# Own tokens loaded behind the shift and scale blocks, and three projection heads multiplied under the loads

## What was changed

The loads of the own six groups move behind the fourteenth w_ada block, and their normalising (squares, sums, root, inverse, product) moves out of the opening into the head loop, one group in each of its first six turns. The own groups are staged in the memory where the normalised result goes (hT gets the layout 6 groups x 16 chunks x 256 tokens) and in a few free places. For the four groups of the other half, VectorE adds the four squared quarters, so that TensorE sums a quarter of the columns. Three x heads of the other half instead of two are accumulated under the loads, from weights in places of their own. ScalarE scales two thirds of the own tokens, VectorE the last third; the first own product moves from turns 2 to 4 of the loop to turn 5, the second to turn 6.

```diff
-OPEN_MODS = (0, 1, 1, 1, 1, 1, 1, 1, 2, 2)
-LATE_MODS = (1, 2, 1, 1, 1, 1, 1, 0)
+OPEN_MODS = 4
+LATE_MODS = (0, 0, 0, 1, 1, 2, 2, 2)
...
-    hT = at(HT, [128, 16, NOWN], BF16, "hT")
+    hT = at(HT, [128, 6, 16, 256], BF16, "hT")
-    xso = [at(o_, [128, 16, 256], F32, "xso") for o_ in (X16, CH, GY)]
-    GROUPS = [(x_oth[i], hTo, i * 256) for i in range(4)] + [(x_own[i], hT, i * 256) for i in range(6)]
-
-    oxr = [at(r5 + 4096, [128, 1028], F32, "oxr"), at(CH + 14528, [128, 1028], F32, "oxr")]
+    rso = [at(SGU + 4128 + i * 1024, [128, 256], F32, "rso") for i in range(2)]
+    AST = X16 + 12288
+    sqo = [at(AST + 16384 + i * 4096, [128, 1024], F32, "sqo") for i in range(3)]
+    xso = [at(o_, [128, 16, 256], F32, "xso") for o_ in (HT, HT + 16384, HT + 32768, GY, HT, AST, HT + 16384, AST, HT + 32768, AST)]
...
@@ pe @@
+        for i_ in range(4):
+            b = open_bank(6, "ss", i_)
+            E.wait_ge(sq_added.h, sq_added.at(i_, 2))
+            for c in range(4):
+                i = E.matmul(ps(b, 256), lhsT=ones_f[:, :], rhs=sqo[0][:, c * 256:(c + 1) * 256], start=c == 0, stop=c == 3)
+            i.then_inc(bk.full[b], 1)
+            mod_block(*open_mods[i_])
+        for n in range(OPEN_MODS, 16):
+            mod_block(*open_mods[n])
+            x_progress(known_chunks(open_mods[:n]))
+        x_progress(16)
+        for h, b in enumerate((6, 0, 1)):
+            open_bank(b, "xo", h, 2)
+            product(b, lambda c: wx[h][:, c, :], lambda c: hTo[:, c, 1024:1026], 2).then_inc(bk.full[b], 1)
...
+        def own_sums(g):
+            b = open_bank(None, "ss", 4 + g)
             for k in range(4):
-                E.wait_ge(sq_done.h, sq_done.at(i_, k))
+                E.wait_ge(sq_done.h, sq_done.at(4 + g, k))
                 for c in range(4):
-                    i = E.matmul(ps(b, 256), lhsT=ones_f[:, :], rhs=sqo[k % 2][:, c * 256:(c + 1) * 256],
+                    i = E.matmul(ps(b, 256), lhsT=ones_f[:, :], rhs=sqo[(4 * g + k) % 3][:, c * 256:(c + 1) * 256],
                                  start=k + c == 0, stop=k * 4 + c == 15)
                 if k < 3:
-                    i.then_inc(sq_read.h, sq_read.up(i_, k))
+                    i.then_inc(sq_read.h, sq_read.up(g, k))
                 else:
                     i.then_inc(bk.full[b], 1)
...
+        oth_x(3)
         oth_te(0)
-        oth_x(2)
+        oth_x(4)
         oth_te(1)
-        oth_x(3)
+        oth_x(5)
         xw = None
         for h in range(8):
             if h + 2 < 8:
                 oth_te(h + 2)
-            if h + 4 < 8:
-                oth_x(h + 4)
-            if h == 2:
+            if h < 6:
+                own_sums(h)
+            if h + 6 < 8:
+                oth_x(h + 6)
+            if h == 5:
                 xw = take(("x", 0))
-                E.wait_ge(own_scaled.h, own_scaled.at(15))
-            if 2 <= h < 5:
-                b = own_tile("x", 0, h - 2, xw)
-            if h == 4:
+                for t in range(3):
+                    if t < 2:
+                        E.wait_ge(own_scaled.h, own_scaled.at(t, 15))
+                    else:
+                        E.wait_ge(last_scaled.h, last_scaled.at(15))
+                    b = own_tile("x", 0, t, xw)
                 leave_at_bank(("x", 0), b)
-            if h == 5:
-                own_tiles("x", 1)
             if h == 6:
                 own_gates(0, 0)
+                own_tiles("x", 1)
@@ act @@
+        def scale_own(t, lo, hi):
             for c in range(lo, hi):
                 if c == 0:
-                    E.wait_ge(xn_done.h, xn_done.at(9, 8))
-                if c % 2 == 0:
-                    E.wait_ge(s1_done.h, s1_done.at(c // 2))
-                    mb, mu = bk.of("mod", 0, c // 2)
+                    E.wait_ge(xn_done.h, xn_done.at(5 + 2 * t, 8))
+                    E.wait_ge(s1_done.h, s1_done.at(7))
+                    mb, mu = bk.of("mod", 0, 7)
                     E.wait_ge(bk.free[mb], mu)
-                h_ = hT[:, c, 0:512]
-                E.activation(out=h_, in_=h_, func=AF.Identity, scale=ec(s1, 0, c, 0), bias=ec(modT, 0, c, 0))
-                h_ = hT[:, c, 512:1536]
-                E.activation(out=h_, in_=h_, func=AF.Identity, scale=ec(s1, 0, c, 1),
-                             bias=ec(modT, 0, c, 1)).then_inc(own_scaled.h, own_scaled.up(c))
-
-        for i_ in range(10):
-            E.wait_ge(xso_in[i_ % 3], 16 * (i_ // 3 + 1))
+                e = 0 if t == 0 else 1
+                E.activation(out=own_h(c, t), in_=own_h(c, t), func=AF.Identity, scale=ec(s1, 0, c, e),
+                             bias=ec(modT, 0, c, e)).then_inc(own_scaled.h, own_scaled.up(t, c))
...
+        def squares(i_):
+            E.wait_ge(xso_in[i_], 16)
...
+        for i_ in range(4):
+            squares(i_)
+            root(i_)
...
+        oth_ev(2)
         oth_te(0)
-        oth_ev(2)
+        oth_ev(3)
         oth_te(1)
+        oth_ev(4)
         oth_sqrt(0)
-        scale_own(scaled, 16)
-        oth_ev(3)
         for h in range(8):
             if h + 2 < 8:
                 oth_te(h + 2)
+            if h == 0:
+                oth_ev(5)
+            if h < 6:
+                squares(4 + h)
             if h + 1 < 8:
                 oth_sqrt(h + 1)
-            if h + 4 < 8:
-                oth_ev(h + 4)
-            if 2 <= h < 5:
-                own_xt(0, h - 2)
+            if h < 6:
+                root(4 + h)
+            if h + 6 < 8:
+                oth_ev(h + 6)
+            if 2 <= h < 6:
+                scale_own(h // 2 - 1, h % 2 * 8, h % 2 * 8 + 8)
             if h == 5:
                 for t in range(3):
-                    own_xt(1, t)
+                    own_xt(0, t)
             if h == 6:
                 own_gates(0, 0)
             if h == 7:
+                for t in range(3):
+                    own_xt(1, t)
                 own_gates(0, 1)
@@ dve @@
+        def add_squares(i_):
+            for n, k in enumerate((1, 2, 3)):
+                E.wait_ge(sq_done.h, sq_done.at(i_, k))
+                if n:
+                    E.wait_ge(sq_added.h, sq_added.at(i_, n - 1))
+                E.tensor_tensor(out=sqo[0][:, :], in0=sqo[0][:, :], in1=sqo[(0, 1, 2, 1)[k]][:, :], op=ALU.add).then_inc(sq_added.h, sq_added.up(i_, n))
...
+        scaled = 0
+        for i_ in range(4):
+            add_squares(i_)
+            normalise(i_)
+            mod_add(*open_mods[i_])
+        E.wait_ge(xn_done.h, xn_done.at(3, 8))
+        for n in range(OPEN_MODS, 17):
+            scale_oth(scaled, known_chunks(open_mods[:n]))
+            scaled = known_chunks(open_mods[:n])
+            if n < 16:
+                mod_add(*open_mods[n])
+
+        def scale_last():
+            E.wait_ge(xn_done.h, xn_done.at(9, 8))
+            for c in range(16):
+                E.tensor_scalar(out=own_h(c, 2), in0=own_h(c, 2), scalar1=ec(s1, 0, c, 1), scalar2=ec(modT, 0, c, 1),
+                                op0=ALU.mult, op1=ALU.add).then_inc(last_scaled.h, last_scaled.up(c))
...
+            if h < 6:
+                normalise(4 + h)
+            if h == 5:
+                scale_last()
                 for b_ in (uxr, uxc[0], uxc[1]):
                     clear(b_, "uxr")
-            if h == 4:
+            if h == 6:
                 own_conv(0)
                 own_cast(0)
@@ pool @@
+            if key == ("ada", 0, 0):
+                wx_load(0)
+                wx_load(1)
+            if key == ("ada", 0, 1):
+                wx_load(2)
...
@@ sp @@
-        for i_ in range(10):
-            if i_ >= 3:
-                E.wait_ge(xn_done.h, xn_done.at(i_ - 3, 8))
-            E.dma_start(out=xso[i_ % 3][:, :, :].rearrange("p a b -> p (a b)"), in_=GROUPS[i_][0]).then_inc(xso_in[i_ % 3], 16)
+        def group(i_):
+            E.dma_start(out=xso[i_][:, :, :].rearrange("p a b -> p (a b)"), in_=GROUPS[i_][0]).then_inc(xso_in[i_], 16)
+
+        for i_ in range(4):
+            group(i_)
+        if ring:
+            n = ring.index["ada", 0, 6]
+            E.wait_ge(w_full[n % 16], 16 * (n // 16 + 1))
+        E.wait_ge(xn_done.h, xn_done.at(2, 8))
+        for i_ in (4, 5, 6, 8):
+            group(i_)
+        E.wait_ge(xn_done.h, xn_done.at(5, 8))
+        group(7)
+        E.wait_ge(xn_done.h, xn_done.at(7, 8))
+        group(9)
```

More of the change, by code:

```diff
@@ L35 @@
 ORD = (3, 4, 5, 6, 7, 0, 1, 2)
-OPEN_MODS = (0, 1, 1, 1, 1, 1, 1, 1, 2, 2)
-LATE_MODS = (1, 2, 1, 1, 1, 1, 1, 0)
+OPEN_MODS = 4
+LATE_MODS = (0, 0, 0, 1, 1, 2, 2, 2)
 V_FIRST = (range(0, 2), (2,), (3,), (4,), (5,))
-GOW_AFTER = (("ada", 2, 5), ("ada", 3, 3), ("ada", 3, 5), ("ada", 3, 7), ("ada", 4, 1), ("y", 6), ("y", 7))
+GOW_AFTER = (("x", 1), ("ada", 3, 3), ("ada", 3, 5), ("ada", 3, 7), ("ada", 4, 1), ("y", 6), ("y", 7))
 class Sig:
@@ L70, in __init__ @@
         self.count = 8
+        self.order = range(8)
     def rotate(self):
-        b = self.next
-        self.next = (b + 1) % self.count
+        b = self.order[self.next]
```

(124 more changed lines are left out.)

## The program it belongs to

```python
h = _rmsnorm(x, p['norm1_g']) * (1.0 + scale1) + shift1    # shift1, scale1: two of the six parts of silu(cond) @ w_ada + b_ada
proj = h @ p['w_in']
y_rg = proj[..., :D_RG]
x_rg = proj[..., D_RG:2 * D_RG]                            # 8 heads of 128 columns
uv = jax.nn.gelu(proj[..., 2 * D_RG:])
xc = _centred_dwconv(x_rg, p['conv_w'], p['conv_b'])
hf, hf_last = _rglru_dir(xc, h0[:, 0], ...)                # gates (sigmoid of a 128 x 128 product for each head), then a scan
hb, hb_last = _rglru_dir(xc, h0[:, 1], ..., True)          # the same from the other end
rg_out = jax.nn.gelu(y_rg) * (hf + hb)
mix = jnp.concatenate([rg_out, ch_out], axis=-1) @ p['w_out']
...
```

## Where the time went without the edit

| what | value |
|---|---|
| time, median of 3 runs | 2078.04 us (2077.49 to 2078.41) |
| the profiled execution | span 2074.4 us on the slowest core (2063.9 to 2074.4 us over the cores) |
| busy share of the span | PE 93%, DVE 66%, ACT 41% |
| first 49.8 us | PE 31.7 us busy, DVE 13.7, ACT 18.2, DMA share 0.95 |
| 49.8 to 184 us | PE 90.2 us busy, DVE 59.4, ACT 56.1, DMA share 0.95 |
| 304 to 480 us | PE 176.0 us busy, DVE 154.4, ACT 143.2, DMA share 0.61 |
| chain that ended last | PE 81%, DMA 8%, DVE 6%, issue 3%, ACT 2% |

### Profiler output for the unedited kernel

One profiled execution on the slowest core, in us unless ns is written; L12 is line 12 of the kernel. 1 busy time (PEld: TensorE's weight loads), 2 busy tenths in 40 slices (PEclk: granted clock), 3 DMA queues, 4 the chain that ended last, 5 costly groups with the idle time before them and its releaser, 6 DMA issues.

```text
span 2074.4 us, 37439 instructions; the slowest of 8 cores (2063.9 to 2074.4 us)
## 1 busy us (share of the span) xinstructions
PE 1934.6 (93%) x12674; PEld 1164.7 (56%) x12674; DVE 1375.0 (66%) x2267; ACT 846.0 (41%) x1463; POOL 127.0 (6%) x243
## 2 busy tenths in 40 slices
PE   6675979999999999899999999999998999999994
PEld 5552435556485556566666666665555666666653
DVE  2444887997702348797667667669876666666676
ACT  3326877887411122243342342444431432432431
POOL 0001100010001000000000000000000000000000
PEclk9886989999999999999999999999999999999997
DMA  9989585676838988466666666667788666666663
GB/s 231 253 189 166 101 146 95 122 127 114 177 63 147 216 191 189 90 122 114 113 120 117 112 118 121 112 129 157 139 177 184 123 112 115 120 115 113 120 120 124
DMA packets 55049, 286.01 MB, mean 138 GB/s; under 512 B 6352, under 2 KB 13648, under 8 KB 28496
## 3 DMA queue, kind: packets, MB, share of 16 engines
q0 software_dynamic: 34416, 224.15, 62.3%
q1 hardware_dynamic: 20448, 59.48, 8.5%
HBM read 488.85 MB, written 18.89 MB: 245 GB/s over the span
## 4 chain that ended last, share of the span: by engine, by line
PE 81%; DMA 8%; DVE 6%; issue 3%; ACT 2%; DVEq 0%; SPq 0%; ACTq 0%; POOL 0%; POOLq 0%
PE ps L786 49%; PE ps L541 12%; PE ps L775 8%; PE ps L672 4%; DMA w_ff<-w_ff 2%; PE ps L601 2%; DMA xso<-x_own 2%; DMA xso<-x_oth 1%; DMA w_ada<-w_ada 1%; PE ps L858 1%; PE ps L888 1%; DMA w_out<-w_out 1%; PE ps L663 1%; PE ps L559 1%; PE ps L589 1%
## 5 line engine op out<-in xcount | busy, mean ns | idle before, releaser
L1178 ACT ACTIVATE ps<-ps 128x384 f32<-128x384 f32 x366 | 173.9, 475 | 501.7 <-PE ps L786 501.4
L786 PE MATMUL ps<-h2T,w_ff 128*128 128x384 bf16 x1488 | 264.8, 327 | 8.0 <-ACT aT L1161 3.9
L786 PE MATMUL ps<-aT,w_ff 128*128 128x384 bf16 x1408 | 251.0, 327 | 8.0 <-DMA w_ff<-w_ff 8.0
L786 PEld LDWEIGHTS ps<-h2T,w_ff 128*128 128x128 bf16 x1488 | 145.3, 98 | 106.5 <-issue 11.5
L786 PEld LDWEIGHTS ps<-aT,w_ff 128*128 128x128 bf16 x1408 | 137.7, 98 | 100.9 <-issue 10.8
L1697 DVE SCALAR_TENSOR_TENSOR xA<-ps,modT,xA 128x384 f32<-128x384 f32 (+2 forms) x244 | 118.9, 509 | 99.5 <-PE ps L786 52.2
L786 PE MATMUL ps<-h2S,wS 128*128 128x384 bf16 x992 | 182.2, 327 | 0.4 <-DVE h2S L1616 0.4
L786 PE MATMUL ps<-aS,wS 128*128 128x384 bf16 x960 | 175.9, 326 | 0.0
L1161 ACT ACTIVATE aT<-ps 128x384 bf16<-128x384 f32 x256 | 124.4, 489 | 53.8 <-DVE ps L1665 29.5
L1672 DVE TENSOR_TENSOR ps<-ps,rest 128x384 f32<-128x384 f32 x124 | 69.8, 566 | 108.5 <-PE ps L786 72.2
L1839 POOL DMA_DIRECT2D w_ff<-w_ff x128 | 67.6, 528 | 1141.3 <-PE ps L786 1034.3
(11 more groups left out here) (188 smaller groups left out, 3037.2 us busy)
## 6 DMA issues: line engine op xcount, KB each, us to landing
w_ff<-w_ff POOLq DMA_DIRECT2D x128, 1024.0 KB, 8.4
w_ada<-w_ada POOLq DMA_DIRECT2D x48, 1024.0 KB, 13.7
w_out<-w_out POOLq DMA_DIRECT2D x16, 1024.0 KB, 13.2
xso<-x_own SPq DMA_DIRECT2D x6, 2048.0 KB, 19.7
xso<-x_oth SPq DMA_DIRECT2D x4, 2048.0 KB, 24.3
xA<-x_res SPq DMA_DIRECT2D x16, 384.0 KB, 18.8
xB<-x_res SPq DMA_DIRECT2D x16, 384.0 KB, 33.7
x1s<-xB SPq DMA_DIRECT2D x16, 384.0 KB, 3.6
```

What stands on the lines that cost most here:

```text
L786: i = E.matmul(ps(b, HALF), lhsT=aop(x, an)[:, k, :], rhs=bop(x, bn, k), start=first and k == 0, stop=k == 7, skip_group_check=not first)
L1178: i = E.activation(out=ps(b, HALF), in_=ps(bank_of(x, frm), HALF), func=AF.Identity)
```

## A guess before measuring

Loads bound the kernel up to the last shift block, then the head loop until TensorE is gapless: 40 us gained, 60 or more lost, gapless near 326 us, about 22 later; so 2100 us, 1.1% slower, range 2070 to 2124.

## On the chip

Run time went up by 4.4%.

The changed kernel takes 2174.89 us (median; 2167.59 to 2178.05) where the kernel before takes 2078.22: 1.0437 times as long, 95% interval 1.0387 to 1.0487. Some executions fall into a slower state, in which cores show a lower granted clock; the ratios here are of the fast executions alone, the medians of all.

What follows compares the result with a forecast made beforehand.

Steps and rivals of the forecast that it cites:

- All that counts is when TensorE starts to work without a gap: After about 304 us TensorE's work is unchanged, so the change is worth what it shifts that point.
- Each engine would have 130 to 140 us of work in the loop: From the last shift block on, TensorE, VectorE and ScalarE each have 130 to 140 us of work; ideal overlap only repays 40.
- the forecast's stage: The head loop, from the last shift block, at 184 us before the change, to about 304 us, where TensorE becomes gapless.
- The loop would take some 60 us more, by waits of ScalarE in each turn and a serial tail of about 40 us: In the head loop, imperfect overlap and a serial end add some 60 us, against 40 us gained in the opening.
- both kinds of wait: ScalarE waits each loop turn for the root's sum, and in the first two also for an x head queued behind it.
- The serial tail: At the loop's end, last root, normalising, scaling, own product, convolution and gates follow one another, about 40 us.
- The opening would end 35 to 40 us sooner: Six own groups' loads, 37 us, leave the opening and a third x head costs 3; end near 150 us, not 190.
- The other side, a higher clock for a busier TensorE: In the loop, a clock above 0.83 and almost full overlap end the stage near 296 us, kernel 2070; chance of faster 0.18.

## Looking back

### Why the prediction missed: the work was sized nearly right, the waiting far too small

The measured time is 2174.9 us where 2100 was forecast, with 2070 to 2124 as the range: slower, as forecast, but by 4.4% and not 1.1%.

The main cause: the change moves the squaring, summing and normalising of the own tokens out of the opening, where it ran under loads that were needed anyhow, into a head loop whose engines already had little slack. In the loop, which runs from the first gates (the products after the convolution of the first head) to the point from which TensorE works without a gap, it cost 100 us, and under the loads only 38. That is shown by putting the work back under the loads, with the scaling, the first own products and the load order that go with it, and keeping the rest of the change: the loop fell from 224.6 to 124.7 us, the opening grew by 38, and the kernel took 2113 us instead of 2175. So this explains 62 of the 97 us.

1. *All that counts is when TensorE starts to work without a gap.* Right: that point moved from 304.2 to 398.8 us, 94.6 us, and the time by 96.7.

2. *Each engine would have 130 to 140 us of work in the loop.* Nearly right: 132.5 us for TensorE, 140.6 for VectorE, 139.4 for ScalarE from the first gates on, and 148.7, 151.9 and 143.4 from the last shift block on, where the forecast's stage began. The six sums took 58 us and not 48, and VectorE's scaling of the last third of the own tokens, 5 us, was left out of the sum.

3. *The loop would take some 60 us more, by waits of ScalarE in each turn and a serial tail of about 40 us.* This is the step that failed. The mechanism was named and its size was not: the waits in the turns got no price of their own, and the loop took 117 us more, 107 before and 225 after (124 more counted from the last shift block). About 41 to 54 us of that are work added to each engine; the rest is waiting that the orders of the engines make. The five turns from the third to the last gates went from 61.5 to 115.1 us. In a turn of 24 us ScalarE worked 19 and stood still 4.6, in two waits for TensorE's sums; in each of the first two of the five it waited another 5.8 us for an x head's product queued behind the sums. The prediction named both kinds of wait, but not that they close a ring with the gates, which stand behind the sums on TensorE and so behind ScalarE's own scalings and gates. Moving the squares ahead of the gates in ScalarE's order, with no work changed, gave back 27.5 us of the five turns, 18 of them in the two with an x head, and took the kernel to 2142 us. Cutting the sums to a quarter (the means then cover a quarter of the features) gave back 22.8 us and left ScalarE busy 49.6 of 50 us. Taking 3.4 us of scaling out of ScalarE's turn made the turns that hold it 3.5 us shorter. So both are shown: waits that the order makes, and under them a floor of ScalarE's and VectorE's work, about 18 us a turn where the kernel before took 12.

4. *The serial tail.* From the last gates to the gapless stretch it took 27.5 us before and 77.5 after. The forecast had a tail of about 40 us, from the last root to the own gates, and that part was shorter, 29 us (344.5 to 373.7). But the last root itself came 23 us after the last gates, behind the last squares and 10 us of sums, and behind the own gates came 25 us more: 11 of the second own product, and at the end 9.6 in which TensorE waited for weights. That last wait is read from the trace and wasn't tried apart.

5. *The opening would end 35 to 40 us sooner.* Too much: the last shift block was multiplied 29 us sooner, at 154.7 us, and the first gates came 22.6 us sooner, at 174.2, as the 10 us product of a further x head now stands ahead of them (VectorE had their input ready at 167.7). The own groups' loads, released by the fourteenth block at 133 us, took 51% of the DMA engines from the last blocks and from the weights of that x head, which landed 35 us after they were asked for. With these loads released later, behind the weights of x head 5, the last shift block came at 145.6 us and the first gates at 160.0, 37 us sooner than before the change and so within the forecast, but the loop still took 223 us and the kernel 2157.

6. *The other side, a higher clock for a busier TensorE.* It went the other way: TensorE, with gaps in every turn, was granted 0.79 over the loop, where the loop of the kernel before had 0.87; in the five turns it was 0.78 instead of 0.91.

The Trainium skill, "PSUM — Partial Sum Buffer", section "Engine vs sequencer instructions", says that the queues of ScalarE, VectorE and GpSimd are strict first-in, first-out. The trace agrees: ScalarE stood still for 2.46 us at a root that waited for sums, with the next scalings behind it. The Trainium skill's page "DMA: Bandwidth & Descriptors", section "SWDGE vs HWDGE vs iDMA", says that GpSimd's transfers and those of the hardware queues feed different queues of each DMA engine and that the engine goes round between them. The trace agrees: with both at work their shares were 51.3% and 48.6%.

What stays open: the 35 us by which the kernel with the own work back under the loads is still behind the old one (first gates 16 us later, with the product of a further x head ahead of them; loop 17 us longer). In that loop TensorE was as long busy as in the old one, 91.6 us, with some 90 instructions fewer, at a granted clock of 0.70 instead of 0.87. Three heads under the loads, the place of the later weights and that kernel's own order are candidates; they were not taken apart.

### What to carry to other kernels

Work that runs under a load-bound stage can cost little there, here 38 us where it cost 100 in the loop; before it is moved, count for the stage that takes it up not only the busy time it adds to each engine but the ring it closes: follow one turn from engine to engine in program order, and if each engine's next work stands behind another's last, the turn is the sum of the pieces and not the longest of them. Here the largest engine sum was 141 us and the stage took 225. When a load must come behind another one, release it behind the last transfer that is urgent, not one that is merely close to the last: here the later load took half of the DMA engines' time from the moment it started.

### What the runs showed of the hardware that was not expected

- A stage with shorter TensorE work lost clock as well: with the sums cut to a quarter, 250 to 300 us had 18.6 us of TensorE work and a granted clock of 0.52, close to the lower of the two levels (1.2 GHz), and a pair of gate products then took 1.01 us instead of 0.59.
- Over 100 to 133 us the weights' queue alone kept the DMA engines full (102%) and landed 169 GB/s; with the tokens' queue beside it, over 133 to 165 us, the same full engines landed 259 GB/s. A stretch of full engines is not a stretch of fixed bandwidth: the weights' 2.53 MB took nearly as much of the engines' time (48.6%) as the tokens' 5.73 (51.3%).
- With two thirds of the own tokens left unscaled, cores 0, 1, 4 and 5 were granted 0.81 in a gapless stretch and the other four cores of the same execution 1.00; the runs don't say why.
